# A hybrid RWKV and attention trunk: attention in head pairs, predicated RWKV levels, and an output product in three split passes

**Trace summary.** The page is one execution under the profiler, slowest core; times in us unless marked ns, Lnnn a source line. Parts: engine busy times, 40 slices in busy tenths (PEclk is TensorE's granted clock), DMA queues, the critical chain, the costliest instruction groups (busy, mean ns, idle before and its releaser), DMA issues.

```text
span 860.1 us, 11304 instructions
## 1 busy us (share of the span) xinstructions
PE 756.6 (88%) x4606; PEld 537.6 (63%) x4606; DVE 345.1 (40%) x636; ACT 296.9 (35%) x537; POOL 142.9 (17%) x160
## 2 busy tenths in 40 slices
PE   3999999998999899899989994999988779776994
PEld 3877778955677687786864473655545335333783
DVE  3323453377455666665331155112111111133456
ACT  6322334067473663744420120011101000033465
POOL 3000010254351621513200001011111110000000
PEclk9999999999999999999999995999999899896997
DMA  8233333020000000002056574799999999996001
GB/s 286 85 98 98 99 98 98 2 65 11 1 1 2 1 1 1 1 2 99 1 226 271 218 314 174 301 423 417 421 420 420 420 419 421 412 379 248 1 25 73
DMA packets 41446, 151.60 MB, mean 176 GB/s; under 512 B 5937, under 2 KB 19889, under 8 KB 28337
## 3 DMA queue, kind: packets, MB, share of 16 engines
q1 hardware_dynamic: 36784, 142.39, 42.0%
q0 software_dynamic: 4608, 8.46, 2.6%
HBM read 146.67 MB, written 12.62 MB: 185 GB/s over the span
## 4 chain that ended last, share of the span: by engine, by line
PE 57%; DMA 12%; DVE 10%; ACT 8%; SPq 7%; issue 5%; DVEq 0%; POOL 0%; POOLq 0%; ACTq 0%
PE psum L1480 11%; PE psum L1714 7%; DMA arena<-w_in 7%; PE psum L1633 6%; SPq L586 5%; PE psum L1583 3%; PE psum L1730 3%; PE psum L1476 3%; DMA arena<-p_in 3%; PE psum L1592 2%; ACT L787 2%; PE psum L1778 2%; PE psum L1793 2%; PE psum L1663 2%; SPq L592 2%
## 5 line engine op out<-in xcount | busy, mean ns | idle before, releaser
L1714 PE MATMUL psum<-arena 128*64 128x256 f32 x1024 | 123.4, 403 | 22.6 <-DMA arena<-w_in 21.7
L1480 PE MATMUL psum<-parts 128*128 128x512 f32 x528 | 126.3, 398 | 3.5 <-DVE parts L1133 2.2
L1714 PEld LDWEIGHTS psum<-arena 128*64 128x64 f32 x1024 | 77.4, 146 | 73.8 <-DMA arena<-w_in 28.8
L1480 PEld LDWEIGHTS psum<-parts 128*128 128x128 f32 x528 | 99.8, 190 | 29.0 <-issue 8.4
L732 POOL TENSOR_TENSOR arena<-arena 128x512 f32<-128x512 f32 x40 | 54.9, 1374 | 91.5 <-issue 69.6
L978 ACT ACTIVATE arena<-psum,arena 128x256 f32<-128x256 f32 x16 | 7.6, 474 | 170.0 <-PE psum L1714 170.0
L1730 PE MATMUL psum<-arena 128*64 128x512 f32 x256 | 58.5, 598 | 7.6 <-ACT arena L980 7.6
L1323 DVE SCALAR_TENSOR_TENSOR arena<-psum,arena 128x256 f32<-128x256 f32 x16 | 7.7, 484 | 141.9 <-ACT arena L978 141.9
L1633 PE MATMUL psum<-arena 128*128 128x512 f32 x128 | 56.5, 593 | 2.3 <-DMA arena<-w_out_in 2.3
L1128 DVE TENSOR_TENSOR parts<-arena,parts 128x2048 fp32r<-128x2048 f32 x13 | 30.0, 2311 | 59.5 <-ACT parts L850 59.4
L1200 DVE TENSOR_TENSOR arena<-psum,arena 128x512 f32<-128x512 f32 x40 | 27.5, 689 | 52.7 <-PE psum L1592 44.6
(11 more groups left out here) (252 smaller groups left out, 1176.2 us busy)
## 6 DMA issues: line engine op xcount, KB each, us to landing
arena<-w_in SPq DMA_DIRECT2D x64, 1024.0 KB, 24.6
arena<-w2e_in SPq DMA_DIRECT2D x32, 1024.0 KB, 24.9
arena<-w_in_in SPq DMA_DIRECT2D x13, 1024.0 KB, 5.6
arena<-w_out_in SPq DMA_DIRECT2D x2, 2048.0 KB, 7.8
arena<-gate_w_in SPq DMA_DIRECT2D x4, 1024.0 KB, 18.4
arena<-y_rows SPq DMA_DIRECT2D x8, 512.0 KB, 7.2
arena<-x_in SPq DMA_DIRECT2D x4, 512.0 KB, 4.9
arena<-bias_in SPq DMA_DIRECT2D x8, 256.0 KB, 2.8
```

The source lines that it names most:

```text
L1480: ins = pe.matmul(zb, w[:, n % 2, k, c:c + P], h[:, k, :], start=first, stop=last)
L1714: ins = pe.matmul(bank(2 + s)[64 * e:64 * e + 64, m * DE:(m + 1) * DE], x_slot_t[s][:, k, 64 * e:64 * e + 64], sb[w][:, e, k, :], start=(k ...
```

**Timings so far.**

| | us |
|---|---|
| median of 3 runs (lowest to highest) | 864.38 (860.6 to 865.66) |
| the profiled execution's own time | 861.95 |
| its span in the profile | 860.1 |

**Computes.**

```python
hn = rms_norm(h, norm_mix_w)
z = hn @ w_in                                   # 1024 x 3328
y_rwkv = rwkv7_time_mix(token_shift_mix(z[..., :N_RWKV_IN], mu), ...)
q, k, v = split(z_att, 3)
y_att = chunk_band_attention(q, k, v, rel_bias) # chunks of 64; softmax over 9 chunks
h = h + concatenate([y_rwkv, y_att]) @ w_out    # 1024 x 1024
h = h + hierarchical_moe(rms_norm(h), ...)      # 32 experts, top 2 of one group
gate = sigmoid(rms_norm(h) @ ple_gate_w + b)
h = h + gate * (p @ ple_proj_w)
return rms_norm(h, final_norm_w)

def rwkv7_recurrence(...):                      # one step, for each head
    sa = einsum('bhij,bhj->bhi', state, a_t)
    state = (state * w_t[:, :, None, :] + sa[..., None] * b_t[:, :, None, :]
             + v_t[..., None] * k_t[:, :, None, :])
    y_t = einsum('bhij,bhj->bhi', state, r_t)
```

**Change tried.**

- Attention: the units of a head pair alternate. Queries of a pair share one tile, and each head's score product contracts over its own 64 partitions, where it had 128 partitions of which 64 held zeros. There are four score banks for two. Bias and maximum are one VectorE instruction instead of two. The copies of the transposed probabilities go in turns to ScalarE and VectorE.
- Recurrence: the score products contract over each head's 64 partitions, with 256 columns each for 512. The levels use the scores unmasked; the mask goes into a predicated copy of the result, which takes the place of an addition, and GpSimd's masking for each level is gone. The first step of the inverse is a predicated copy into an identity that GpSimd writes. The chunk products contract over 64 rows. Buffers of the preparation move for pairs 1 to 3, so that w_out's place is free after pair 0.
- Output projection: w_out is loaded behind the first pair. GpSimd splits it and the rows of y (VectorE the last row) in high and low float32r parts, and each product is three float32r passes.
- The high part of w_out lies where expert set 0 goes, so that set 0 is loaded after the last output product, ahead of set 2 and behind set 1; it was loaded first.
- Ten products whose results nobody reads run on TensorE, five ahead of the routing's counts and five ahead of the first expert.

```diff
-        m_level = [grid(104, 8, P), grid(108, 8, P)]
+        chunk_scores = grid(88, NT, 2, 2, 2, P)
+
         t_inv = grid(112, 8, P)
         t_inv_t = grid(116, 8, P)
         m_t = grid(120, 8, P)
-        bk_chunk = grid(124, NT, 2, 2 * P)
+        bk_rows = grid(124, NT, 2 * P)
         v_rows = grid(136, NT, P)
         rhs = grid(132, NT, 2, P)
         wy = grid(138, NT, 2, 2, HD)
@@ -149,27 +152,24 @@
         r_eff = grid(150, T)
...
+        ar_dec = [grid(b, NT, 2, P) for b in (160, 44, 8, 44)]
+
+        def prep_rows(kib):
+
+            return [grid(kib, T)] + [grid(kib - 152, T)] * (NP - 1)
+
+        b_inc, k_inc, b_end, k_end, sgw, iclr, cum, cum_x, dec, cum_e, kkn, knorm = (
+            prep_rows(kib) for kib in (170, 172, 174, 164, 180, 182, 184, 186, 188, 190, 192, 194))
         k_mod = grid(204, T)
 
         lora_w = [grid(152, 3, DR), grid(0, 3, DR)]
 
         h_res = grid(88, NT, D)
         w_out = grid(160, KD, D)
+        w_out_lo = part_at(160, KD * D).rearrange("p (k n) -> p k n", k=KD)
+        w_out_hi = part_at(8, KD * D).rearrange("p (k n) -> p k n", k=KD)
+        y_hi_rows = [part_at(60 + 2 * q, T) for q in range(NP)] + [part_at(b, T) for b in (192, 194, 158, 68)]
+        y_lo_rows = [part_at(60 + 2 * (8 + q), T) for q in range(NP)] + [part_at(196 + 2 * q, T) for q in range(NP)]
         n_feat = grid(184, NT, KD, P)
         router_w = grid(204, KD, NG + NE)
...
+            return [(2 * pr + par, i) for pr in range(NP) for i in range(NT) for par in range(2)]
+
+        def att_score_bank(u):
+
+            return bank((0, 4)[(u // 2) % 2] + u % 2)
 
...
+        SPLIT_ORDER = ("y4", "y5", "y6", "y7", "y0", "y1", "w4", "w5", "w6", "w7", "w0", "w1", "w2", "y2", "w3")
+
+        def score_bank(t, h):
+
+            return bank((6, 2)[t % 2] + h)
+
+        def score(t, h, kind, x):
+
+            return chunk_scores[:, t, h, kind, x, :]
+
         def n_of(s):
 
-            return within.rearrange("p n (h x t) -> p n h x t", h=2, x=2)[:, 2 * s:2 * s + 2, :, 0, :]
+            return chunk_scores[:, 2 * s:2 * s + 2, :, B_SIDE, A_ROW, :]
...
-                sp.wait_ge(att_s_read, 4 * (h - 4) + 4)
+                sp.wait_ge(att_s_read, 8 * ((h - 4) // 2 + 1))
                 bias_load(h)
 
             w_out_v = a["w_out"].rearrange("(k p) n -> p k n", p=P)
-            sp.wait_ge(unit_in_used, NP)
+            sp.wait_ge(unit_in_used, 1)
+            sp.wait_ge(prep_out, 1)
+            sp.wait_ge(rp_ready, 1)
+            sp.dma_start(w_out[:, 4:8, :], w_out_v[:, 4:8, :]).then_inc(w_out_in[1], 16)
+            sp.dma_start(w_out[:, 0:4, :], w_out_v[:, 0:4, :]).then_inc(w_out_in[0], 16)
             sp.wait_ge(prep_out, NP)
-            sp.dma_start(w_out[:, 0:4, :], w_out_v[:, 0:4, :]).then_inc(w_out_in[0], 16)
-            sp.wait_ge(rp_ready, NP)
-            sp.dma_start(w_out[:, 4:8, :], w_out_v[:, 4:8, :]).then_inc(w_out_in[1], 16)
             sp.dma_start(router_w, a["router_w"].rearrange("(p k) n -> p k n", k=KD)).then_inc(router_in, 16)
             sp.dma_start(router_b, a["router_b"].to_broadcast([P, NG + NE])).then_inc(router_in, 16)
             sp.wait_ge(y0_mm, NP)
@@ -591,9 +614,6 @@
                     src = a["w2e"].rearrange("e (p k) f -> e p (k f)", k=KE)
                     sp.dma_start(w2_sb[i % NSET][:, e].rearrange("p k f -> p (k f)"), src[i + e * NPAIR]).then_inc(w2e_in[i % NSET], 16)
 
-            sp.wait_ge(prep_mm, 5 * NP)
...
-            load_up(0)
-            load_down(0)
             sp.wait_ge(yr_ready, NP)
             load_up(1)
             load_down(1)
@@ -601,6 +621,8 @@
                 sp.wait_ge(h_ready, 2 * t + 2)
                 sp.dma_start(token_rows[t * P:(t + 1) * P, 0:D], h_res[:, t, :]).then_inc(rows_out, 16)
             sp.wait_ge(op_mm, 2 * NT)
+            load_up(0)
+            load_down(0)
             load_up(2)
             sp.wait_ge(rs2_ready, 2)
             sp.dma_start(token_rows.rearrange("(n p) d -> p n d", p=P)[:, :, D:XW], rs2_wide).then_inc(rows_out, 16)
...
                 h, i = units()[u]
                 n = P * (i + 1)
@@ -722,20 +728,47 @@
             pool.memset(state, 0.0).then_inc(rwkv_zero, 1)
             pool.wait_ge(rwkv_zero, 1)
 
+            def split_y(row):
+
+                src = z[:, 8 + row, :] if row < NP else y_att[:, row - NP, :]
+                chain(copy(y_hi_rows[row], src))
+                pool.tensor_tensor(y_lo_rows[row], src, y_hi_rows[row].bitcast(F32), ALU.subtract).then_inc(split_ready, 1)
+
+            def split_w(row):
+
+                chain(copy(w_out_hi[:, row, :], w_out[:, row, :]))
+                pool.tensor_tensor(w_out_lo[:, row, :], w_out[:, row, :], w_out_hi[:, row, :].bitcast(F32), ALU.subtract).then_inc(split_ready, 1)
+
             for p in range(NP):
-                pool.wait_ge(within_ready, NT * (p + 1))
-                for l in range(1, LV + 1):
-                    m = LV * p + l - 1
-                    for s in range(2):
-                        if m >= 2:
-                            pool.wait_ge(x_mm, 2 * (m - 2) + s + 1)
-                        pool.tensor_tensor(heads4(mats(m_level[m % 2])(s)), n_of(s), over(level_mask(l)), ALU.mult).then_inc(mt_ready, 1)
-                        pool.wait_ge(mt_ready, 2 * m + s + 1)
-                    if l >= 2:
-                        for k in (2 * l - 4, 2 * l - 3):
-                            slot(k, p + 1 if p + 1 < NP else None)
-                for k in (NSLOT - 2, NSLOT - 1):
-                    slot(k, p + 1 if p + 1 < NP else None)
+                for s in range(2):
+                    if p:
+                        pool.wait_ge(w_mm, 2 * (p - 1) + s + 1)
+                    else:
+                        pool.wait_ge(att_pv, NP)
+                    copy(mats(t_inv_t)(s), ident.unsqueeze(1).to_broadcast([P, 4, P])).then_inc(eye_ready, 1)
+                    pool.wait_ge(eye_ready, 2 * p + s + 1)
+                slot(1, p + 1 if p + 1 < NP else None)
+                if p == 0:
+                    pool.wait_ge(unit_in_used, 1)
+                    pool.wait_ge(att_y, NP)
+                    for row in (4, 5, 6):
+                        split_y(row)
+                if p == 1:
+                    pool.wait_ge(yr_ready, 1)
+                    split_y(7)
+                    split_y(0)
+                if p == 2:
+                    pool.wait_ge(yr_ready, 2)
+                    split_y(1)
+                if p == 3:
+                    pool.wait_ge(unit_in_used, NP)
+                    for half in (1, 0):
+                        pool.wait_ge(w_out_in[half], 16)
+                    for row in (4, 5, 6, 7, 0, 1, 2):
+                        split_w(row)
+                    pool.wait_ge(yr_ready, 3)
+                    split_y(2)
+                    split_w(3)
 
 
...
-                dve.tensor_tensor(prob[:, u % PROBS, 0:n], bank(4 + u % 2)[:, 0:n], bias_w[:, h % 4, T - n:T], ALU.add).then_inc(att_s_read, 1)
-                dve.wait_ge(att_s_read, u + 1)
-                dve.tensor_reduce(nmax[:, u:u + 1], prob[:, u % PROBS, 0:n], AX.X, ALU.max, negate=True).then_inc(att_max, 1)
+                dve.tensor_tensor_reduce(out=prob[:, u % PROBS, 0:n], in0=att_score_bank(u)[:, 0:n], in1=bias_w[:, h % 4, T - n:T], scale=-1.0, scalar=-NEG * 1e8,
+                                         op0=ALU.add, op1=ALU.min, accum_out=nmax[:, u:u + 1]).then_inc(att_s_read, 1)
+
+            def evac_t(u):
+                h, i = units()[u]
+                if u % 8 == 1 and u >= 16:
+                    dve.wait_ge(att_pv, u // 8 - 1)
+                dve.wait_ge(att_tr, u + 1)
+                dve.tensor_copy(prob_t[:, (h // 2) % 2, 1, pt_col(i, 0):pt_col(i, i) + P], bank(7)[:, 0:P * (i + 1)]).then_inc(att_pt[1], 1)
 
             def invert(u):
                 dve.wait_ge(att_exp, u + 1)
                 dve.reciprocal(prow_inv[:, u:u + 1], psumrow[:, u:u + 1]).then_inc(att_inv, 1)
...
-                    dve.tensor_tensor(within[:, t, :].rearrange("p (h n) -> p h n", h=2), bank(6).rearrange("p (h n) -> p h n", h=2), mask_2h, ALU.mult).then_inc(within_ready, 1)
-                    dve.wait_ge(s2_mm, NT * p + t + 1)
-                    dve.tensor_tensor(across[:, t, :].rearrange("p (h n) -> p h n", h=2), bank(7).rearrange("p (h n) -> p h n", h=2), mask_2h, ALU.mult).then_inc(across_ready, 1)
+                    for h in range(2):
+                        dve.wait_ge(score_mm[h], NT * p + t + 1)
+                        dve.tensor_tensor(chunk_scores[:, t, h].rearrange("p k x t -> p k (x t)"), score_bank(t, h).rearrange("p (k n) -> p k n", k=2), mask_2h, ALU.mult).then_inc(score_ready[h], 1)
                     if t % 2 == 0:
                         continue
                     s = t // 2
-                    dve.wait_ge(within_ready, NT * p + t + 1)
-                    chain(dve.tensor_tensor(heads4(mats(t_inv_t)(s)), n_of(s), over(level_mask(0)), ALU.mult))
```

(129 more changed lines are left out.)

206 lines of the change are left out of this document (75 added, 131 removed).

**Forecast.** TensorE was taken to bound the stages up to the output projection, DMA the expert passes. Attention -8, recurrence -26, output projection -16 and late set 0 +11 sum to -39; with 3 us for gathers, 864 goes to 828 us (808 to 848).

**After the run.** The edit saved 2.9% of the run time.

| | us |
|---|---|
| before, beside it: median of 4 runs (lowest to highest) | 863.99 (860.6 to 865.66) |
| after: median of 4 runs | 837.88 (836.93 to 840.08) |
| ratio to before, 95% interval | 0.9706 (0.967 to 0.9743) |
| span of the profiled execution, before and after | 860.1 and 838.3 |

The account below looks back on a forecast made before the run.

Parts of the forecast that it names:

- Heads side by side in the recurrence: Recurrence pairs: scores (6.9 us) and chunk products (about 5 us) halve, 6 us; in all 6.5 us a pair, 26 us.
- the shorter start of the inverse: Recurrence, each pair: the shorter start adds about 1 us to the 6 us from halved products.
- The masking that GpSimd loses: Recurrence: GpSimd's masking was said to be off the path; no gain was counted for its removal.
- VectorE come near to a limit: Recurrence pair: with products halved, VectorE, busy 37.8 of 59 us, comes near to the limit; 6.5 us a pair counted.
- GpSimd's splits: Last pair: its slots and GpSimd's splits keep some of the output projection's gain, so 16 us was counted for both parts.
- The wait for w_out: Output projection: it no longer waits 7.9 us for w_out; counted with the three passes as 16 us.
- Three passes instead of one float32 product: Output projection: three float32r passes cost 0.69 us against 0.86, 11 us over 64 products.
- Attention: Attention scores: 20 products, 17 us; two heads side by side halve it, 8 us, and a little more from VectorE's fused step.
- fused VectorE step: Attention: VectorE's fused step gives a little more beyond the 8 us from heads side by side.
- Expert set 0 late: Routing: 6.3 MB more ahead of the norm factors, 15 us at 418 GB/s; idle DMA time absorbs part, 11 us lost.
- slower gathers: Behind the output products: 3 us put on top of the sum for slower gathers.

**Why the prediction was right, and where its sizes were wrong.**

The forecast was 828 us (808 to 848); the kernel went from 864.0 to 837.9 us. Direction and range held. The gain was 26 us and not 36. The main cause of the measured gain is the recurrence, which took 208.8 us for 225.1: products of two heads overlap on TensorE, and GpSimd's masking no longer holds up VectorE. Attention gave 5 to 7.5 us. The output products fell from 60.6 to 49.6 us, but routing gave 10.4 us back.

- **Heads side by side in the recurrence: right mechanism, size too large.** The forecast put 6.5 us on each pair of heads, 26 in all; the trace has 3.3, 5.5, 5.4 and 2.1 us, 16.3 in all. Products of two heads on different partitions do overlap. The chunk products took 2.8 us a pair for 5.5, and 4.0 us when those of one half were put in a row; eight products of the scores took 2.14 us alternating and 2.9 us in runs of four. The Trainium skill says in TensorEngine Tiling (Array Packing), section Key Properties, that different tiles can execute weight loads and products in parallel; the trace agrees, and it shows that the order of issue decides how much of it is had. By the start times the scores gained 2.6 us a pair (6.9 to 4.3; 3.4 were forecast, since the overlap was taken as complete) and the chunk products 2.7, together 5.3. Against that TensorE now waits 0.55 us for VectorE's last step matrix ahead of the scores and 0.8 and 0.7 us for ScalarE's copies ahead of the first level, where it waited 0.25 us before: 1.8 us lost a pair, so nothing was left of the 1 us for the shorter start of the inverse.
- **The masking that GpSimd loses was put off the path: wrong.** Before, GpSimd masked for 7 us without a pause in a middle pair. Beside it two VectorE instructions took 1.61 and 1.63 us, and TensorE waited 2.38 us for VectorE. With the masking gone the same two take 0.49 and 0.69 us and the wait is 0.37 us. These 2.0 us bring a middle pair from 5.3 less 1.8 to the 5.4 or 5.5 us that it gained. Nor did VectorE come near to a limit: its busy time in a middle pair fell from 37.1 to 32.3 us, by these two instructions and by the start of the inverse (1.5 us for 4.2). The first pair has no such gain, since GpSimd splits rows of y there: one of the two instructions still takes 1.65 us and TensorE still waits 1.48 us. In the kernel with float32 output products and no splits they take 0.69 and 0.46 us. No run put the masking alone back; this rests on the rows before and after, and on that kernel.
- **GpSimd's splits: a price allowed for, the mechanism not seen.** The forecast counted 16 us for the wait and the passes together where its terms give 19, for the last pair's sequential part and the splits, without saying how they would cost. In the last pair GpSimd splits w_out for 24 us without a pause. Beside it, the second of VectorE's two first state copies takes 2.31 us; it takes 0.19 when GpSimd waits for it. TensorE stands still for 2.2 us and then, from 385 to 390 us, has a mean granted clock of 0.75. With the splits begun behind this copy the pair's stretch took 49.4 us for 53.1, at a clock of 1.00; the time, 835.1 us for 837.9, isn't clear of the noise. The Trainium skill states in SBUF — State Buffer, section SBUF: two separate sides, that VectorE and GpSimd share a port pair, that it is locked for VectorE instructions in a 2-port mode (a float32 copy inside SBUF is named) or with two inputs from SBUF, and that the engine that starts first keeps it to the end of its instruction. The trace agrees: the copy starts 0.08 us behind GpSimd's subtraction of 2.34 us and ends with it, at 386.27 and 386.22 us. VectorE's predicated copies out of PSUM were not slowed in the same time (0.74 us against 0.73 in the pair before it).
- **The wait for w_out was read from the chain of waits: wrong.** The forecast took 7.9 us off, since the chain before has w_out's DMA for 7.92 us from 436.48. But TensorE had the last pair's own chunk products to do until 442: its own idle time was 2.3 us. This is its row before:

```profile
444.45 1.13 PE L1633 MATMUL psum<-arena 128*128 128x512 f32 x2 [2.31 <-DMA arena<-w_out_in]
```

  After the change it waits 1.2 us for a copy of ScalarE at the same place. So the early load was worth about 1 us, not 7.9, and this 1 us is part of the last pair's 2.1.
- **Three passes instead of one float32 product: right.** 64 products at 0.69 us for 0.86 were to give 11 us; the stage went from 60.6 to 49.6 us. Of the wait's 7.9 us and the passes' 11 the forecast had counted 16 together, and 12 came (11.0 and about 1).
- **Attention: right mechanism, size mostly right.** 8 us were forecast for score products side by side. Attention took 41.1 us for 46.0 in the first profiled execution and 38.5 us in another of the same program, whose granted clock stayed at 1.00. Score products of 512 columns for two heads took 1.06 us together, where one took 0.86 before, and in the second execution TensorE was busy for 34.5 us for 41.5. In the first execution the last value products took 4.5 us at a granted clock of 0.50, for 2.4 at the full clock; ahead of that TensorE had been busy for 3.35 of 5 us. But the same idle times stand ahead of them in the execution whose clock didn't fall. No run put attention's products in another order, and none took the fused VectorE step back alone.
- **Expert set 0 late: right.** 11 us and 3 us for slower gathers were forecast; routing took 10.4 us and the rest 1.5 us more, 12 in all for 14. The 32 KB store of the norm factors landed after 23.9 us, for 7.2 before, behind 10 MB of weights. Moved ahead of set 2's weights it landed after 15.2 us, routing took 36.0 us for 42.0, and the kernel 832.4 us for 837.9.
- **The price of the split as a whole wasn't reckoned.** The forecast summed all parts and never set the three passes against what they bring along. With float32 products, no splits and set 0 loaded early, the kernel took 832.0 us for 837.9: the 11 us of the passes were paid back in full by routing (30.8 us for 42.0), and the splits cost the last pair 3.6 us and the first one a wait of 1 us. The gain of the change is that of the recurrence and attention; the split product brings nothing on the whole.

What stays open: why the clock falls at the end of attention in some executions and not in others, and what the ten products without a use bring. The granted clock in routing went from 0.67 to 0.80 with them (0.89 where set 0 was loaded early), but no run leaves them out.

**What to carry to other kernels.**

A DMA piece in the chain of waits isn't idle time of the engine behind it: read the engine's own row and the idle time in brackets there before putting the piece into a sum. Work of GpSimd isn't off the path merely because its own results come in time: here it lengthened VectorE's instructions beside it, and TensorE waited for those. So compare the durations of VectorE's instructions with and without GpSimd beside them, one by one; a mean over two hid that only the second was slow. When a faster product needs a second copy of its operand, price the buffer that it takes: here 11 us of TensorE time went against 11 us of routing behind a small store that was queued behind 10 MB of weights, and moving that one store ahead was worth 4 to 5.5 us. Products on the two halves of the partitions should alternate closely in the order of issue.

**What the runs showed of the hardware.**

- Two float32 products of 128 columns on different halves of the partitions took 0.22 us together; in a run on one half each took 0.22 us, the time of a product on all 128 partitions. The rows on which a product works don't shorten it, only its neighbour does.
- With the two halves in turns of two products, the scores took no longer (1.07 us a tile in either order); with turns of four more than half of the overlap was lost (2.9 us for two tiles).
- A 64x64 copy of VectorE inside SBUF took 0.17 to 0.19 us with GpSimd idle. One that began 0.08 us behind a 128x1024 subtraction of GpSimd took 2.31 us and ended with it, while a predicated copy from PSUM beside the same work kept its 0.74 us.
- Beside GpSimd's 128x512 multiplications two 128x512 instructions of VectorE inside SBUF took 1.61 and 1.63 us; with GpSimd idle 0.49 and 0.69 us.
- The gather of rows took 4.4 us behind the weights' transfers and 8.1 us beside them.
